# Two transfers for the first quarter of x, and another order of VectorE's work around the first q chunk, in a two-block fp32 kernel

## The chip, the cores and the metric

The kernel runs on one core of one Trainium2 chip. The metric is the device time of one execution in microseconds (us); three timed runs of the kernel before gave 728.14, 729.43 and 730.09 us, median 729.43.

## The reference, cut to what matters

Two transformer blocks over x of 256 rows and 1024 columns, all in fp32. The first block normalizes x and multiplies it by one wide matrix whose columns are q, k, v, u and gate values; q and k are then normalized per head of 64 columns:

```
h = rms_norm(x, attn_norm_w)                      # 256 x 1024
q, k, v, u, g = split(h @ w_in)                   # w_in: 1024 x 7168
q = rms_norm(q per head of 64, q_norm_w)          # k alike
a = diff_attention(q1, q2, k1, k2, v)             # softmax - lam * softmax, with a bias table
c = depthwise_conv(u_a * sigmoid(u_b), 31 taps)   # then layer norm and silu
x = x + (sigmoid(g_a) * (rms_norm(a) @ w_proj_attn) + sigmoid(g_b) * (c @ w_proj_conv)) @ w_out
x = x + (silu(gate) * up) @ w_down                # gate, up = rms_norm(x) @ w_gate_up
```

The second block (another attention, a linear recurrence and a second MLP) follows and is not touched by the change.

## The kernel before, in words

**Products.** Every fp32 product is made of three fast ones: the weight and the activation are each split in a rounded high part and a low part (what the rounding left), and TensorE adds high*high, low weight*high and high weight*low in PSUM. ScalarE makes a weight's high part (`split_high`, L618), and VectorE or GpSimd (called POOL in the rows) its low part, one subtraction of two SBUF tiles, `raw - w_hi` (`split_low`, L942, on VectorE; L599 on GpSimd).

**Units.** The weights are cut in chunks of 512 columns and each chunk in units of four k-tiles (512 x 512 values, a tile of 128x2048). The chunks come as u0, q0, k0, u1, v0, q1, ...; units 0 and 1 are u0, 2 and 3 are q0, 4 and 5 are k0, 6 and 7 are u1, 8 and 9 are v0. A unit costs TensorE 24 matmuls of 512 columns. Raw weights, high and low parts have three buffers each. `on_pool(u)` gives GpSimd the low parts of units 7 to 28 except 18; VectorE makes those of units 0 to 6 and the rest. The sums of a chunk stand in one of two PSUM buffers (`acc`), so the first unit of chunk c starts only when chunk c-2 has been taken out of it: unit 6 (u1) waits for the normalized q0 (`norm_qk("q", 0)`, L1006), unit 8 (v0) for the normalized k0.

**Order.** Each engine runs its own list of instructions, written out by step s: step s stands beside unit s, and each engine prepares unit s + 2 in it (`LEAD`). An engine never goes past an instruction that waits. `Q0` is step 4 (the q0 chunk is complete), `K0` is step 6.

**The first q chunk.** At step Q0 ScalarE squares the q0 sums, VectorE adds the squares per head (`tensor_reduce`, L1172), GpSimd scales these sums (L517) and raises them to the power -0.5 (L505, `qk_power`), and VectorE multiplies (`norm_qk`, L1006; it reads q from PSUM and the factors from SBUF). GpSimd's next instruction after that power is the low part of unit 7. The same follows for k0 at step K0, where GpSimd does `qk_power("k", 0)` ahead of the low part of unit 8.

**Conv taps.** In between, VectorE works off 31 taps x 8 channel tiles of the convolution, so many per step as `TAPS_AT` says (`conv_step`, L989 for the first tap of a tile, L995 for the others). A tap reads one tile from SBUF and the running sum from PSUM.

**VectorE's list around q0, before:** low part of unit 5, 8 taps (step 3); q0 sums, 4 taps, low part of unit 6 (step 4); q0 norm, 6 taps (step 5); k0 sums, 13 taps (step 6).

**The start.** x comes transposed, in quarters of two k-tiles (`x_quarter`, 260 KB each); SyncE (SP) issues the first and then the weight pieces of units 0 to 2 (one k-tile, 256 KB each), ScalarE's queue issues the very first weight piece and the other three quarters. ScalarE then rounds the two x tiles of the first quarter (L629), then the first two weight pieces (L623), and so on; TensorE starts a k-tile's matmuls as soon as both are there.

Of the kernel before, what the change touches and what calls it, by code (L numbers as in the profile page):

```python
# [14 lines left out]
P = 128  # L15
# [6 lines left out]
UK = 4  # L22
# [61 lines left out]
def build(nc, a, out):  # L84
# [14 lines left out]
    end = {key: last[c] + 1 for key, c in number.items()}  # L99
# [32 lines left out]


    CONV_OPS = TAPS * KT
    TAPS_AT = {3: 8, 4: 4, 5: 6, 6: 13, 7: 14, 8: 12, 9: 11, 10: 14, 11: 10, 12: 11, 13: 7, 14: 11, 15: 13, 16: 7, 17: 11, 18: 16, 19: 8, 20: 8, 21: 13, 22: 13, 23: 10, 24: 12, 25: 11, 26: 12}
    quota = {}
    done_ops = 0
    avail = {}
# [13 lines left out]
    with ExitStack() as ctx:  # L152
# [12 lines left out]
        def sem(name):  # L165
            return ctx.enter_context(nc.semaphore(name))
# [55 lines left out]
        x_t = sb("x_t", [P, KT, S + 4], at=x_at)  # L222
# [53 lines left out]


        raw_in = [sem(f"raw_in{i}") for i in range(RAW)]
        x_loaded = [sem(f"x_loaded{g}") for g in range(UK)]
        piece_in = [sem(f"piece_in{k}") for k in range(PIECED * UK)]  # L280
        x_summed, x_mean = sem("x_summed"), sem("x_mean")
        x_squared, gains_kept = sem("x_squared"), sem("gains_kept")
# [11 lines left out]
        stage_turned, stage_hi, stage_lo = sem("stage_turned"), sem("stage_hi"), sem("stage_lo")  # L294
# [108 lines left out]
        def x_quarter(eng, g):  # L403
            src = a["xt"].rearrange("(k p) s -> p k s", p=P)
            eng.dma_start(x_t[:, 2 * g:2 * g + 2, :], src[:, 2 * g:2 * g + 2, :]).then_inc(x_loaded[g], 16)
# [9 lines left out]
        @block.sync  # L415
        def _(sp):
            x_rows = a["x"].rearrange("b (t p) d -> p (b t) d", p=P)

            x_quarter(sp, 0)
            for u in range(PIECED):  # L420
                for kt in range(UK):
                    if u or kt:
                        piece(sp, u, kt)
            for u, (c, k0, nk, _, _) in enumerate(units):
                if u < PIECED:
                    continue
                _, _, w, col, pair, _, _ = chunks[c]
                n = w.shape[-1]
                if u >= RAW:
                    sp.wait_ge(w_hi_ready, u - RAW + 1)  # L430
                    sp.wait_ge(w_lo_pool if on_pool(u - RAW) else w_lo_dve, low_no[u - RAW])
                width = CW if pair is None else CW // 2
                for b in range(CW // width):
                    src = bass.AP(tensor=w.tensor, offset=w.offset + k0 * P * n + col + b * (pair or 0),
                                  ap=[[n, P], [P * n, nk], [1, width]])
                    sp.dma_start(raw[:, u % RAW, 0:nk, width * b:width * (b + 1)], src)\
                        .then_inc(raw_in[u % RAW], 16)
                if u == PIECED + 1:
                    sp.dma_start(vec_t[:, :, :], a["vectors"]).then_inc(vecs_loaded, 16)
                    sp.dma_start(onehot[:, :], a["bucket_onehot"]).then_inc(onehot_loaded, 16)  # L440
                    lam_src = bass.AP(tensor=a["lams"].tensor, offset=a["lams"].offset, ap=[[0, P], [1, 4 * HD]])
                    sp.dma_start(lam_in.rearrange("p a b -> p (a b)"), lam_src).then_inc(lam_loaded, 16)
                if READS <= u < READS + 4:
                    if u == READS:
                        sp.wait_ge(rel_stored, 16)
                    step = P // SHIFTS
                    for r in (2 * (u - READS), 2 * (u - READS) + 1):
                        src = bass.AP(tensor=rel_dram, offset=P - 1 - r,
                                      ap=[[RELS - step, SHIFTS], [RELS * SHIFTS, H], [1, S]])
                        sp.dma_start(bias[r:P:step, :, :], src).then_inc(bias_loaded, 16)  # L450
                if chunks[c][0] == "g" and chunks[c][1] in (0, 2) and k0 == 0:
                    i = chunks[c][1]
                    if i:
                        sp.wait_ge(qk_turned, 8)
                    gb = a["gate_b"]
                    src = bass.AP(tensor=gb.tensor, offset=gb.offset + (D if i else 0), ap=[[0, P], [1, D]])
                    dst = gate_bias_2 if i else gate_bias
                    sp.dma_start(dst.rearrange("p a b -> p (a b)"), src).then_inc(gate_bias_in[i // 2], 16)
                if u == begin["res", 0]:
                    sp.wait_ge(conv_lo_ready, 2)  # L460
                    sp.wait_ge(conv_hi_ready, 2)
                    sp.dma_start(x_res[:, :, :], x_rows).then_inc(x_reloaded, 16)
                if u == begin["res", 2]:
                    sp.wait_ge(pool_consts, 4)
                    for half in range(2):
                        for tile, w_g in ((wr_g, a["w_rg_2"]), (wi_g, a["w_ig_2"])):
                            ps = slice(HD * half, HD * half + HD)
                            src = w_g.rearrange("o (c b) i j -> b i (o c) j", b=2)[half]
                            sp.dma_start(tile[ps, :, ps], src).then_inc(lru_w_in, 16)
            o_rows = out.rearrange("b (t p) d -> p (b t) d", p=P)  # L470
            for i in range(2):
                for t in range(NT):
                    sp.wait_ge(added, 12 + 2 * i + t + 1)
                    cols = slice(CW * i, CW * (i + 1))
                    sp.dma_start(o_rows[:, t, cols], x_res[:, t, cols]).then_inc(stored, 16)
            sp.wait_ge(stored, 16 * 2 * NT)
# [129 lines left out]
        def _(act):  # L606
# [14 lines left out]
            def first_high(u, kt):  # L621
                act.wait_ge(piece_in[UK * u + kt], 16)
                nc.scalar.activation(w_hi[:, u, kt, :], raw[:, u, kt, :], ACT.Copy)\  # L623
                    .then_inc(first_hi if kt < UK - 1 else w_hi_ready, 1)

            def first_stage(g):
                act.wait_ge(x_loaded[g], 16)
                for kt in (2 * g, 2 * g + 1):
                    nc.scalar.activation(h_hi[:, kt, :], x_t[:, kt, 0:S], ACT.Copy, scale=x_t[:, kt, S:S + 1])\  # L629
                        .then_inc(stage_hi, 1)  # L630

# [11 lines left out]
                nc.scalar.activation(dst[:, 2 * g:2 * g + 2, :], aux[:, bank, :].rearrange("p (a b) -> p a b", a=2),  # L643
                                     ACT.Copy, scale=scale).then_inc(s_out, 1)

            first_stage(0)
            first_high(0, 0)
            first_high(0, 1)
            first_stage(1)
            first_high(0, 2)  # L650
# [287 lines left out]
        def _(dve):  # L938
# [6 lines left out]
            def first_low(u, kt):  # L945
                dve.wait_ge(*((first_hi, (UK - 1) * u + kt + 1) if kt < UK - 1 else (w_hi_ready, u + 1)))
                nc.vector.tensor_tensor(w_lo[:, u, kt, :], raw[:, u, kt, :], f(w_hi[:, u, kt, :]), ALU.subtract)\
                    .then_inc(first_lo if kt < UK - 1 else w_lo_dve, 1)

            def first_stage(g):  # L950
                dve.wait_ge(stage_hi, 2 * g + 2)
                for kt in (2 * g, 2 * g + 1):
                    nc.vector.scalar_tensor_tensor(out=h_lo[:, kt, :], in0=x_t[:, kt, 0:S], scalar=x_t[:, kt, S:S + 1],
                                                   in1=f(h_hi[:, kt, :]), op0=ALU.mult, op1=ALU.subtract)\
                        .then_inc(stage_lo, 1)
# [54 lines left out]
            def glu_product(i, c, t):  # L1010
                dve.wait_ge(sig_made, 2 * i + t + 1)
                if i:
                    dve.wait_ge(glu_turned, i)
                nc.vector.scalar_tensor_tensor(out=glu[:, t, :], in0=acc_of(c, t)[:, 0:256], scalar=rstd[:, 0, t:t + 1],
                                               in1=sig[:, t, :], op0=ALU.mult, op1=ALU.mult).then_inc(glu_made, 1)
# [37 lines left out]
                    scalar=gains[:, 0:1], in1=f(y_hi[:, 2 * g:2 * g + 2, :]), op0=ALU.mult,  # L1053
                    op1=ALU.subtract).then_inc(a_lo, 1)

            first_stage(0)
            first_low(0, 0)
            first_low(0, 1)
            first_stage(1)
            first_low(0, 2)  # L1060
# [15 lines left out]
            for s in range(NU + 1):  # L1076
# [139 lines left out]
                    split_low(s + LEAD)  # L1216
                ahead = 0
                for kind, i in QK:
                    if i < 2 and s == end[kind, i] + 1:
                        ahead = 0 if (kind, i) != ("q", 1) else min(2, quota[s] - early)  # L1220
                        for _ in range(ahead):
                            conv_step(taps_done)
                            taps_done += 1
                        norm_qk(kind, i)
# [3 lines left out]
                if s in ended and ended[s][0] == "u" and ended[s][1] > 1:  # L1228
                    for t in range(NT):
                        glu_product(ended[s][1], ended[s][2], t)  # L1230
                if s in (Q0, K1):
                    split_low(s + LEAD)
                if s == conv_last:
# [522 lines left out]
```

## Time and profile before

| | |
|---|---|
| median of three timed runs | 729.43 us (728.14 to 730.09) |
| profiled execution | 727.93 us, of which the span from the first to the last instruction is 726.2 us |
| TensorE busy | 719.7 us, 99% of the span |
| VectorE, ScalarE, GpSimd busy | 488.2 us, 390.8 us, 173.1 us |
| TensorE's granted clock | 1.00 of full speed |

In the rows of a timeline the first number is the start in us from the start of the span, the second the time taken (of all the merged instructions, where there is an "x6"); then come engine, line, operation, output and inputs. A bracket at the end gives the idle time of the engine before that row and what ended it. PE is TensorE, PEld its weight loads, DVE VectorE, ACT ScalarE, POOL GpSimd, SP SyncE. Where instructions of one engine follow each other without a wait, a start lies up to 0.08 us ahead of the end of the one before.

### The profile page before, as it was taken

How to read it: one execution, taken by the hardware profiler on the slowest of the kernel's cores; microseconds unless marked ns; L12 is line 12 of the kernel's file. 1: busy time of each engine (PE TensorE's matmuls, PEld its weight loads, DVE VectorE, ACT ScalarE, POOL GpSimd, SP SyncE). 2: the span in 40 equal slices, each digit the busy share in tenths (PEclk: the TensorE clock that was granted, in tenths of full speed). 3: DMA queues.
4: the chain of work that ended last, by engine and by line, in shares of the span. 5: the costliest groups of instructions: out<-in, count | busy, mean ns of one | idle time of the engine just before them, and what ended most of it. 6: DMA issues, size and time to landing. Idle time of an engine off the chain costs nothing.

```text
span 726.2 us, 9011 instructions
## 1 busy us (share of the span) xinstructions
PE 719.7 (99%) x3414; PEld 593.4 (82%) x3414; DVE 488.2 (67%) x660; ACT 390.8 (54%) x501; POOL 173.1 (24%) x113
## 2 busy tenths in 40 slices
PE   8999999999999999999999999999999999999998
PEld 7777888888888888888888888888888888888886
DVE  6899999999977555555556446669856565654532
ACT  7546676655884464444444435578745444543330
POOL 1298989989200030000000001142001000000000
PEclk9999999999999999999999999999999999999999
DMA  9876446544476556665655565543264555456540
GB/s 319 258 219 229 151 141 203 193 157 143 174 250 213 175 174 193 194 192 174 190 188 186 176 204 162 186 174 116 80 211 165 182 175 174 174 185 216 178 145 29
DMA packets 83819, 131.57 MB, mean 181 GB/s; under 512 B 4049, under 2 KB 37017, under 8 KB 83777
## 3 DMA queue, kind: packets, MB, share of 16 engines
q1 hardware_dynamic: 82544, 129.74, 54.3%
q10 hardware_dynamic: 1088, 1.06, 0.5%
q8 instruction: 27, 0.44, 0.2%
q0 software_dynamic: 144, 0.20, 0.2%
q14 instruction: 16, 0.12, 0.0%
HBM read 129.75 MB, written 1.25 MB: 180 GB/s over the span
## 4 chain that ended last, share of the span: by engine, by line
PE 95%; DVE 2%; ACT 1%; POOL 1%; DMA 1%; issue 0%; ACTq 0%
PE acc L1689 28%; PE acc L1691 28%; PE acc L1690 28%; PE aux L1366 4%; PE aux L1409 1%; PE acc L1673 1%; PE acc L1681 1%; PE acc L1677 1%; PE aux L1427 1%; ACT w_hi L618 1%; DMA x_t<-xt_dram 1%; PE aux L1455 0%; POOL qk_r L505 0%; POOL rstd L505 0%; DVE w_lo L942 0%
## 5 line engine op out<-in xcount | busy, mean ns | idle before, releaser
L942 DVE TENSOR_TENSOR w_lo<-raw,w_hi 128x2048 fp32r<-128x2048 f32 x96 | 217.6, 2269 | 119.9 <-ACT w_hi L618 119.9
L618 ACT ACTIVATE w_hi<-raw 128x2048 fp32r<-128x2048 f32 (+1 forms) x115 | 218.1, 1900 | 137.3 <-PE acc L1691 136.3
L1689 PE MATMUL acc<-w_hi,h_hi 128*128 128x512 f32 x616 | 245.5, 399 | 0.4 <-DVE tok L1006 0.4
L1691 PE MATMUL acc<-w_hi,h_lo 128*128 128x512 f32 x616 | 240.6, 391 | 0.0
L1690 PE MATMUL acc<-w_lo,h_hi 128*128 128x512 f32 x616 | 240.0, 390 | 0.0
L1689 PEld LDWEIGHTS acc<-w_hi,h_hi 128*128 128x128 f32 x616 | 115.8, 188 | 25.0 <-issue 1.4
L1691 PEld LDWEIGHTS acc<-w_hi,h_lo 128*128 128x128 f32 x616 | 115.6, 188 | 24.7
L1690 PEld LDWEIGHTS acc<-w_lo,h_hi 128*128 128x128 f32 x616 | 115.9, 188 | 22.5
L599 POOL TENSOR_TENSOR w_lo<-raw,w_hi 128x2048 fp32r<-128x2048 f32 x21 | 97.7, 4666 | 1.5 <-ACT w_hi L618 1.5
L995 DVE SCALAR_TENSOR_TENSOR aux<-glu_t,vec_t,aux 128x256 f32<-128x256 f32 x232 | 93.6, 481 | 0.0
L505 POOL TENSOR_TENSOR rstd<-ms,nhalf 128x2 f32<-128x2 f32 x4 | 10.7, 2674 | 323.8 <-DVE ms L976 311.0
L1689 PE MATMUL acc<-w_hi,m_hi 128*128 128x512 f32 x208 | 81.2, 390 | 0.0
L1691 PE MATMUL acc<-w_hi,m_lo 128*128 128x512 f32 x208 | 81.0, 389 | 0.0
L1690 PE MATMUL acc<-w_lo,m_hi 128*128 128x512 f32 x208 | 80.9, 389 | 0.0
L1691 PEld LDWEIGHTS acc<-w_hi,m_lo 128*128 128x128 f32 x208 | 39.0, 188 | 8.1
L1690 PEld LDWEIGHTS acc<-w_lo,m_hi 128*128 128x128 f32 x208 | 39.1, 188 | 8.1
L1689 PEld LDWEIGHTS acc<-w_hi,m_hi 128*128 128x128 f32 x208 | 39.1, 188 | 8.0
L643 ACT ACTIVATE m_hi<-aux 128x512 fp32r<-128x512 f32 x27 | 15.3, 597 | 54.5 <-PE aux L1366 54.5
L1689 PE MATMUL acc<-w_hi,y_hi 128*128 128x512 f32 x96 | 38.2, 398 | 0.2 <-issue 0.2
L1691 PE MATMUL acc<-w_hi,y_lo 128*128 128x512 f32 x96 | 37.5, 391 | 0.0
L1690 PE MATMUL acc<-w_lo,y_hi 128*128 128x512 f32 x96 | 37.4, 390 | 0.0
L968 DVE TENSOR_TENSOR m_lo<-aux,m_hi 128x512 fp32r<-128x512 f32 x27 | 17.9, 688 | 16.8 <-ACT m_hi L643 16.8
(223 smaller groups left out, 671.3 us busy)
## 6 DMA issues: line engine op xcount, KB each, us to landing
raw<-w_in_dram SPq DMA_DIRECT2D x29, 1024.0 KB, 5.2
raw<-w_down_dram SPq DMA_DIRECT2D x26, 1024.0 KB, 5.0
raw<-w_gate_up_dram SPq DMA_DIRECT2D x44, 512.0 KB, 4.9
raw<-w_up_dram SPq DMA_DIRECT2D x16, 1024.0 KB, 5.5
raw<-w_out_dram SPq DMA_DIRECT2D x8, 1024.0 KB, 5.1
raw<-w_in_dram SPq DMA_DIRECT2D x12, 512.0 KB, 4.8
raw<-w_proj_attn_dram SPq DMA_DIRECT2D x4, 1024.0 KB, 5.1
raw<-w_proj_conv_dram SPq DMA_DIRECT2D x4, 1024.0 KB, 5.1
```

The source lines that it names most:

```text
L505: nc.gpsimd.tensor_tensor(out_, in_, nhalf[:, 0:in_.shape[1]], ALU.pow).then_inc(s_out, 1)
L599: nc.gpsimd.tensor_tensor(w_lo[:, u % SPLIT, 0:nk, :], raw[:, u % RAW, 0:nk, :], f(w_hi[:, u % SPLIT, 0:nk, :]), ALU.subtract).then_inc(w_ ...
L618: nc.scalar.activation(w_hi[:, u % SPLIT, 0:nk, :], raw[:, u % RAW, 0:nk, :], ACT.Copy)\
L643: nc.scalar.activation(dst[:, 2 * g:2 * g + 2, :], aux[:, bank, :].rearrange("p (a b) -> p a b", a=2), ACT.Copy, scale=scale).then_inc(s_o ...
L942: nc.vector.tensor_tensor(w_lo[:, u % SPLIT, 0:nk, :], raw[:, u % RAW, 0:nk, :], f(w_hi[:, u % SPLIT, 0:nk, :]), ALU.subtract).then_inc(w_ ...
L968: nc.vector.tensor_tensor(lo[:, 2 * g:2 * g + 2, :], aux[:, bank, :].rearrange("p (a b) -> p a b", a=2), f(hi[:, 2 * g:2 * g + 2, :]), ALU ...
L995: nc.vector.scalar_tensor_tensor(out=conv_acc(ct) if tap < TAPS - 1 else conv[:, ct, :], in0=glu_t[:, ct, tap:tap + S], scalar=vcol(R_CONV ...
L1366: return nc.tensor.transpose(out_, in_, ident[:, :])
L1409: mm = nc.tensor.matmul(aux[:, SCORE_BANK[m], off:off + K], q_t[ps, hd, P * qb:P * (qb + 1)], k_t[ps, hd, 0:K], start=True, stop=True)
L1689: nc.tensor.matmul(o, x_h, w_hi[:, slot, j, :], start=begin_, stop=False)
L1690: nc.tensor.matmul(o, x_h, w_lo[:, slot, j, :], start=False, stop=False)
L1691: mm = nc.tensor.matmul(o, x_l, w_hi[:, slot, j, :], start=False, stop=end_)
```

## The change

The first x quarter comes as two transfers of one k-tile each, both from SyncE, each with its own semaphore, and ScalarE rounds the first weight piece between the two x tiles (VectorE's low parts follow the same order). `TAPS_AT` moves the 8 taps of step 3 to steps 4 and 5, so that the q0 sums stand ahead of all taps; the q0 norm moves from step 5 to step 4, ahead of the low part of unit 6.

VectorE's list around q0, after: low part of unit 5 (step 3); q0 sums, 8 taps, q0 norm, low part of unit 6 (step 4); 10 taps (step 5); k0 sums, 13 taps (step 6).

```diff
-    TAPS_AT = {3: 8, 4: 4, 5: 6, 6: 13, 7: 14,
+    TAPS_AT = {3: 0, 4: 8, 5: 10, 6: 13, 7: 14,
...
-        x_loaded = [sem(f"x_loaded{g}") for g in range(UK)]
+        x_first = [sem("x_first0"), sem("x_first1")]
+        x_loaded = [None, *(sem(f"x_loaded{g}") for g in range(1, UK))]
...
-            x_quarter(sp, 0)
+            xt_tiles = a["xt"].rearrange("(k p) s -> p k s", p=P)
+            for kt in range(2):
+                sp.dma_start(x_t[:, kt, :], xt_tiles[:, kt, :]).then_inc(x_first[kt], 16)
...
@@ ScalarE
-            def first_stage(g):
-                act.wait_ge(x_loaded[g], 16)
-                for kt in (2 * g, 2 * g + 1):
+            def first_stage(g, tiles=(0, 1)):
+                if g:
+                    act.wait_ge(x_loaded[g], 16)
+                for kt in (2 * g + j for j in tiles):
+                    if g == 0:
+                        act.wait_ge(x_first[kt], 16)
                     nc.scalar.activation(h_hi[:, kt, :], x_t[:, kt, 0:S], ACT.Copy, scale=x_t[:, kt, S:S + 1])\
                         .then_inc(stage_hi, 1)
...
-            first_stage(0)
+            first_stage(0, (0,))
             first_high(0, 0)
+            first_stage(0, (1,))
             first_high(0, 1)
...
@@ VectorE
-            def first_stage(g):
-                dve.wait_ge(stage_hi, 2 * g + 2)
-                for kt in (2 * g, 2 * g + 1):
+            def first_stage(g, tiles=(0, 1)):
+                for kt in (2 * g + j for j in tiles):
+                    dve.wait_ge(stage_hi, kt + 1)
...
-            first_stage(0)
+            first_stage(0, (0,))
             first_low(0, 0)
+            first_stage(0, (1,))
             first_low(0, 1)
...
                 for kind, i in QK:
-                    if i < 2 and s == end[kind, i] + 1:
+                    if i < 2 and s == end[kind, i] + 1 and s != Q0 + 1:
...
+                if s == Q0:
+                    norm_qk("q", 0)
                 if s in (Q0, K1):
                     split_low(s + LEAD)
```

## Rows read from the trace of the kernel before

**Rows 1.** The page: busy time by engine, and the granted clock in 40 slices.
```profile
PE 719.7 (99%) x3414; PEld 593.4 (82%) x3414; DVE 488.2 (67%) x660; ACT 390.8 (54%) x501; POOL 173.1 (24%) x113
...
PEclk9999999999999999999999999999999999999999
```

**Rows 2.** The list of TensorE's waits: total us, times, longest.
```profile
PE aux L1366 <- POOL ident L483: 1.6, 1, 1.6
PE acc L1673 <- ACT w_hi L623: 0.8, 1, 0.8
PE acc L1689 <- DVE tok L1006: 0.4, 1, 0.4
```

**Rows 3.** The chain that ended last, its first four pieces: start us, us, what.
```profile
0.79 3.64 DMA x_t<-xt_dram
...
4.46 0.91 ACT h_hi L629 x2
5.36 0.53 ACT w_hi L623
...
6.03 0.70 PE acc L1673 x2
```

**Rows 4.** The DMA issues: KB each, us to landing; the first weight piece.
```profile
raw<-w_in_dram ACTq DMA_DIRECT2D x1, 256.0 KB, 3.9
```

**Rows 5.** The timeline of the start: the last piece of unit 0.
```profile
9.18 0.63 ACT L623 ACTIVATE w_hi<-raw 128x512 fp32r<-128x512 f32 x1 [0.88 <-DMA raw<-w_in_dram]
...
10.25 0.62 PE L1673 MATMUL acc<-w_hi,h_hi 128*128 128x512 f32 x2
```

**Rows 6.** VectorE's timeline, from the first taps to the k0 sums.
```profile
31.39 0.99 DVE L989 TENSOR_SCALAR aux<-glu_t,vec_t 128x256 f32<-128x256 f32 x2
...
34.64 1.27 DVE L1172 TENSOR_REDUCE qk_ss<-qk_square 128x8 f32<-128x512 f32 x2
...
37.39 2.28 DVE L942 TENSOR_TENSOR w_lo<-raw,w_hi 128x2048 fp32r<-128x2048 f32 x1
39.72 1.29 DVE L1006 TENSOR_TENSOR tok<-acc,qk_r 128x512 f32<-128x512 f32 x2
40.93 2.44 DVE L995 SCALAR_TENSOR_TENSOR aux<-glu_t,vec_t,aux 128x256 f32<-128x256 f32 x6
43.28 1.27 DVE L1172 TENSOR_REDUCE qk_ss<-qk_square 128x8 f32<-128x512 f32 x2
```

**Rows 7.** GpSimd's timeline over the q0 and k0 powers and the low parts.
```profile
36.03 0.65 POOL L517 TENSOR_SCALAR qk_ss<-qk_ss,qk_e 128x8 f32<-128x8 f32 x2 [7.87 <-DVE qk_ss L1172]
36.76 2.93 POOL L505 TENSOR_TENSOR qk_r<-qk_ss,nhalf 128x16 f32<-128x16 f32 x1
39.67 4.63 POOL L599 TENSOR_TENSOR w_lo<-raw,w_hi 128x2048 fp32r<-128x2048 f32 x1
...
48.24 9.30 POOL L599 TENSOR_TENSOR w_lo<-raw,w_hi 128x2048 fp32r<-128x2048 f32 x2
```

**Rows 8.** TensorE's timelines: first matmul of unit 6, first weight load of unit 8.
```profile
41.07 0.50 PE L1689 MATMUL acc<-w_hi,h_hi 128*128 128x512 f32 x1 [0.37 <-DVE tok L1006]
...
53.02 0.19 PEld L1689 LDWEIGHTS acc<-w_hi,h_hi 128*128 128x128 f32 x1 [0.28 <-issue]
```

**Rows 9.** ScalarE's timeline: the high part of unit 7.
```profile
35.35 1.92 ACT L618 ACTIVATE w_hi<-raw 128x2048 fp32r<-128x2048 f32 x1 [2.15 <-PE acc L1691]
```

**Rows 10.** Timelines later on: a high part on ScalarE, then its low part on GpSimd.
```profile
100.88 1.91 ACT L618 ACTIVATE w_hi<-raw 128x2048 fp32r<-128x2048 f32 x1
...
102.87 4.66 POOL L599 TENSOR_TENSOR w_lo<-raw,w_hi 128x2048 fp32r<-128x2048 f32 x1 [0.46 <-ACT w_hi L618]
```

**Rows 11.** Timelines of VectorE and GpSimd: the attention's tiny `st_mix` product, twice.
```profile
91.06 4.66 POOL L599 TENSOR_TENSOR w_lo<-raw,w_hi 128x2048 fp32r<-128x2048 f32 x1
...
93.69 2.04 DVE L1130 SCALAR_TENSOR_TENSOR st_mix<-st_rec,small,st_sum 128x2 f32<-128x2 f32 x1
...
108.55 0.22 DVE L1130 SCALAR_TENSOR_TENSOR st_mix<-st_rec,small,st_sum 128x2 f32<-128x2 f32 x1
```

More of the change, by code:

```diff
@@ L134, in build @@
     CONV_OPS = TAPS * KT
-    TAPS_AT = {3: 8, 4: 4, 5: 6, 6: 13, 7: 14, 8: 12, 9: 11, 10: 14, 11: 10, 12: 11, 13: 7, 14: 11, 15: 13, 16: 7, 17: 11, 18: 16, 19: 8, 20: 8, 21: 13, 22: 13, 23: 10, 24: 12, 25: 11, 26: 12}
+    TAPS_AT = {3: 0, 4: 8, 5: 10, 6: 13, 7: 14, 8: 12, 9: 11, 10: 14, 11: 10, 12: 11, 13: 7, 14: 11, 15: 13, 16: 7, 17: 11, 18: 16, 19: 8, 20: 8, 21: 13, 22: 13, 23: 10, 24: 12, 25: 11, 26: 12}
     quota = {}
```

## The prediction

> **What bounds the kernel now.** I read the page first: TensorE is busy 99% of the span at the full granted clock [rows 1]. So the time is TensorE's work, which the change leaves alone, plus the few places where it waits. The list of its waits comes next [rows 2]: near the change lie 0.8 us ahead of the very first product and 0.4 us for the q0 norm; the longest wait of all is the 1.6 us at the start of the span. The chain that ended last shows why the first product stands at 6.03: x lands at 4.43, ScalarE rounds two x tiles, then the first weight piece [rows 3]. Last come the timelines of VectorE, GpSimd and ScalarE between 29 and 54 us [rows 6, 7, 9]. The reader is to see there that VectorE has no idle time worth naming from 31.39 to 43.28, and that what it does last in that stretch, the k0 sums, starts GpSimd's k0 power, which GpSimd follows with the low part of unit 8. That low part is the first of the two at 48.24, each 4.65 us, and ends at 52.89. Unit 8's first weight load stands at 53.02, after a gap of 0.28 us that the view can only call issue [rows 7, 8]. I read that gap as a wait for GpSimd. So a TensorE that comes earlier to unit 8 gains nothing, unless VectorE's k0 sums come earlier too. Whatever delays VectorE ahead of the k0 sums delays unit 8 one for one, and everything behind it.
>
> **The start.** The edit lets the first weight piece be rounded after one x tile. That piece lands at 0.79 + 3.9 = 4.69 [rows 3, 4]; before, its rounding began at about 5.27 (ahead of 5.36 in the chain, the pieces overlap). If half a quarter lands no earlier than the whole one (4.43), one x tile takes half of 0.91 and the rounding starts near 4.91, 0.4 us earlier; at best it starts at 4.69, 0.58 earlier. But k-tile 3's weight piece arrives only for 9.18, is rounded by 9.81, and TensorE used it at 10.25 [rows 5]. With 0.14 us from rounding to matmul (5.89 to 6.03) [rows 3], TensorE can come 0.30 us earlier there. One more issue on SyncE's queue ahead of the pieces costs between nothing and the 0.4 to 0.5 us of an issue. Bounds for the gain: 0 and 0.58; I take 0.30, because k-tile 3's arrival is set by data that the edit does not make smaller. It moves everything below earlier alike, since the norm of x, the gates and the splits of units 5 to 7 all follow TensorE. I give the next times on the old clock and subtract 0.30 at the end.
>
> **The q0 sums move ahead of the taps.** They start at 31.39 instead of 34.64 [rows 6] and take 1.27, so end at 32.66. From the end of the sums to the end of the power GpSimd took 35.91 to 39.69, 3.78 us [rows 6, 7]; the power now ends at 36.44. The eight taps (31.39 to 34.64, 3.25 us) stand behind the sums and end at 35.91. VectorE then waits about 0.55 us for the power, where it had no wait before. The norm starts at 36.47 instead of 39.72. So far the edit does what it says: by the norm alone unit 6 could go on behind unit 5, without the 0.37 us of [rows 8].
>
> **What stands behind the norm.** The norm gives way to the next instruction after 1.21 us (39.72 to 40.93) [rows 6]: VectorE reaches the low part of unit 6 at 37.68. Behind the earlier power, GpSimd's next instruction is the low part of unit 7. It needs that unit's high part, which ScalarE finishes at 35.35 + 1.92 = 37.27 and which TensorE's unit 4 releases, so it does not move [rows 9]. GpSimd answers such a release in 0.08 us (102.79 to 102.87) [rows 10] and starts at 37.35. Before, the two low parts missed each other: VectorE's ended at 39.67, GpSimd's started at 39.67 [rows 6, 7]. Now GpSimd's starts 0.33 us ahead of VectorE's, and both want two SBUF tiles at once.
>
> What that does can be read elsewhere in this trace. The `st_mix` product, which also reads two SBUF tiles on VectorE, takes 0.22 us alone (at 108.55), but 2.04 us when it starts at 93.69 under a GpSimd low part that runs from 91.06 to 95.72: it ends at 95.73 [rows 11]. So it stood still until GpSimd was done. I take the same for the low part of unit 6, which reads two SBUF tiles as well. Taps and the norm read one SBUF tile (the other is in PSUM); the six taps at 40.93 ran under a GpSimd low part without any such stretch [rows 6, 7].
>
> The Trainium skill speaks against the change here: "SBUF — State Buffer", section "Who interferes with whom", says that a VectorE instruction with two SBUF inputs and a GpSimd instruction that reads SBUF exclude each other for the whole instruction, and that whichever issues first wins. The rows [rows 11] agree for a tile of two columns (2.04 us for 0.22); that a subtraction of 2048 columns is held in the same way no row here shows. By the rule the time would be +4.5 us, as in the sum below; if only the tiny tile were held up, it would be that of the first rival, +0.25.
>
> **The sum.** GpSimd holds until 37.35 + 4.65 = 42.00. The low part of unit 6 then takes 2.28 and ends at 44.28. TensorE, ready for unit 6 at 40.70, starts it near 44.3 instead of 41.07. Behind it on VectorE stand ten taps at 0.392 us (six in 40.93 to 43.28), from 44.20 to 48.12; the k0 sums start at 48.12 instead of 43.28, 4.84 us late. GpSimd has long been free (42.00), so its k0 scaling, power and low part of unit 8 follow at the old distances [rows 7] and end 4.84 us late. TensorE comes from unit 6 to unit 8 in 12.0 us (41.07 to 53.02), at 56.3, and waits another 1.5 us, until 57.9. From there on all engines are late alike: GpSimd and VectorE by 4.84, TensorE too. SyncE's weight transfers that wait for the low part of unit 6 are 4.6 us late as well, but ScalarE uses that data only behind TensorE's unit 6, so this is hidden. Sum: +4.84 for the blocked low part, -0.30 for the start: +4.5 us. The extremes: if VectorE's blocked instruction had lost only the overlap with no restart, 0.1 to 0.2 less; with the start at 0 or 0.58, +4.8 or +4.3. Nothing in [rows 11] allows a blocked instruction to run on at part speed.
>
> Against the profiled execution (727.93, span 726.2 and 1.7 around it) this gives 732.4 us. That execution lies 1.5 us under the median of the timed runs; on the median, 729.43 + 4.5 = 733.9. I predict 733.9, 0.6% slower.
>
> **Rivals.**
> - *VectorE takes the port first.* It decides if the low part of unit 6 starts before that of unit 7, thus if the norm ends 0.33 us earlier or unit 7's high part comes 0.33 us later than I worked out. The taps alone end at 35.91, so without any wait for the power the low part of unit 6 would be asked for at 37.1, ahead of 37.35: a power that ends half a microsecond earlier would do. Against it: power and scaling repeat within 0.1 us for k0 (44.55 to 48.24) [rows 6, 7]. GpSimd then starts at 39.96 and ends at 44.6, before the k0 sums end at 45.1, hidden. VectorE is late by its wait alone, 0.55, so unit 8 by 0.55 - 0.30: +0.25 us, 729.7. Not slower by anything that can be measured. Chance 0.11.
> - *The gap at 53.02 is no wait for GpSimd*, and the two low parts do not collide: then TensorE keeps the 0.37 at unit 6, perhaps the 0.28 at unit 8, and the 0.30 of the start: -0.95 us, 728.5. For it: the view names issue, not GpSimd. Against it: the low part's end and the load lie 0.13 apart. Chance 0.04.
> - *TensorE's clock falls in the new wait.* 3.6 us of idle is more than the longest wait of this trace, 1.6 [rows 2]. If the clock fell to its lower level (1.2 of 2.4 GHz) for all of unit 6, its 6.5 us would double; 1.5 us of that hide in the wait at unit 8; +4.5 + 5.0 = +9.5, 738.9 at worst, and some 736 for a part of the unit. Against it: the clock stood at 1.00 in every slice, the idle at the start included. The Trainium skill, "TensorE: Matmul & The Clock Gate", section "HAM oscillation", warns of idle gaps that lower the clock; no row here shows it. Chance 0.04.
>
> **How the numbers follow.** The blocked low part has 0.81 of the chance; its own range, from the start's bounds and from the base (727.93 or 729.43, the timed runs 2 us apart), is 732.2 to 735.3. About 0.77 of all chance lies in it, so the range reaches into the first rival and to the clock's beginning: 729.4 to 735.6. What a measurement here can tell from no change is 0.3%, 2.2 us. Slower by more: 0.81 + 0.04 = 0.85. The first two rivals hold 0.15, both within 0.3% by their times; 0.02 of that I give to faster, for the second rival at its most, and 0.13 to within.
>
> **What the profile after would show.** Right: the q0 norm at 36.2 or so; the low part of unit 6 drawn at 6 to 6.5 us instead of 2.28, ending 2.2 us behind GpSimd's low part of unit 7; first matmul of unit 6 near 44.0 and of unit 8 near 57.6; the first product of all at 5.5. Wrong: a low part of unit 6 of 2.28 us with GpSimd's drawn longer (the first rival), a unit 8 that starts ahead of the end of its low part (the second), or matmuls of unit 6 at twice their time (the third). The prediction fails if the 0.33 us between the two low parts are not there.

## The result, and the profile after

The changed kernel takes 733.10 us (median of four runs, 732.64 to 733.47) against 728.78 for the kernel before (four runs, 727.78 to 730.09). The ratio is 1.006, 95% interval 1.0043 to 1.0078: slower, by about 4.3 us. The forecast was +4.5 us and 733.9. The profiled execution took 733.47 with a span of 731.7, 5.5 us more than the span before. The 44 runs of the kernel before that were timed beside the experiments lie in two groups, 25 at 727.6 to 728.0 us and 19 at 729.4 to 730.4, and the profiled run (727.93) is of the lower one, so that 4.3 stands between the medians and 5.5 between the profiles.

The page of the kernel after, to be held against [rows 1]: TensorE's busy time grew by 2.6 us although its work is the same, and one slice (the third) has a granted clock below full.

```profile
PE 722.3 (99%) x3414; PEld 595.4 (81%) x3414; DVE 492.8 (67%) x660; ACT 391.1 (53%) x501; POOL 173.5 (24%) x113
...
PEclk9989999999999999999999999999999999999999
```

The list of TensorE's waits of the kernel after (total us, times, longest). Of [rows 2] the wait for the q0 norm is gone, and a wait for a low part nine times as long stands in its place; the wait ahead of the first product is gone too, and two shorter ones stand ahead of the products of k-tiles 1 and 2 (0.38 and 0.17).

```profile
PE acc L1699 <- DVE w_lo L949: 3.6, 1, 3.6
PE aux L1376 <- POOL ident L486: 1.6, 1, 1.6
PE acc L1683 <- ACT w_hi L626: 0.5, 2, 0.4
```

VectorE's timeline of the kernel after, which answers to [rows 6]:

```profile
31.67 1.27 DVE L1180 TENSOR_REDUCE qk_ss<-qk_square 128x8 f32<-128x512 f32 x2
32.85 0.99 DVE L996 TENSOR_SCALAR aux<-glu_t,vec_t 128x256 f32<-128x256 f32 x2
...
36.76 1.29 DVE L1013 TENSOR_TENSOR tok<-acc,qk_r 128x512 f32<-128x512 f32 x2 [0.57 <-POOL qk_r L508]
37.96 6.42 DVE L949 TENSOR_TENSOR w_lo<-raw,w_hi 128x2048 fp32r<-128x2048 f32 x1
44.31 4.00 DVE L1002 SCALAR_TENSOR_TENSOR aux<-glu_t,vec_t,aux 128x256 f32<-128x256 f32 x10
48.22 1.27 DVE L1180 TENSOR_REDUCE qk_ss<-qk_square 128x8 f32<-128x512 f32 x2
```

GpSimd's timeline of the kernel after, which answers to [rows 7]:

```profile
33.79 2.93 POOL L508 TENSOR_TENSOR qk_r<-qk_ss,nhalf 128x16 f32<-128x16 f32 x1
37.62 4.62 POOL L602 TENSOR_TENSOR w_lo<-raw,w_hi 128x2048 fp32r<-128x2048 f32 x1 [0.89 <-ACT w_hi L621]
49.59 0.64 POOL L520 TENSOR_SCALAR qk_ss<-qk_ss,qk_e 128x8 f32<-128x8 f32 x2 [7.36 <-DVE qk_ss L1180]
...
53.18 4.71 POOL L602 TENSOR_TENSOR w_lo<-raw,w_hi 128x2048 fp32r<-128x2048 f32 x1
```

GpSimd's low part of unit 7 starts at 37.62, VectorE's of unit 6 at 37.96, 0.34 us later. The first takes its usual 4.62 and ends at 42.24; the second is drawn at 6.42 instead of 2.28 and ends at 44.38, 2.14 behind GpSimd's. No view names this as a wait: VectorE is drawn busy, and its busy time on the page is 4.6 us longer than before (492.8 to 488.2). The k0 sums start at 48.22 instead of 43.28, and GpSimd's low part of unit 8 ends at 57.89 instead of 52.89.

TensorE's rows of the kernel after, which answer to [rows 8]: the first matmul of unit 6 and the first of unit 8 (the thirteenth product of high parts from the turning of q at 49.8).

```profile
44.53 0.76 PE L1699 MATMUL acc<-w_hi,h_hi 128*128 128x512 f32 x1 [3.56 <-DVE w_lo L949]
...
58.90 0.39 PE L1699 MATMUL acc<-w_hi,h_hi 128*128 128x512 f32 x1
```

The table by stretches of the kernel after (busy us of each engine, granted clock, DMA share, GB/s). The clock column is what to look at: in the wait, without a matmul since 40.97, it falls from 1.00 to 0.50, the lower of the two levels (1.2 of 2.4 GHz), and stays there until some 49.8, through the first half of unit 6, whose matmuls stand 0.43 us apart instead of 0.23.

```profile
42.00:43.00 1.00, 0.00 (x0) 0.00 (x0) 1.00 (x1) 1.00 (x2) 0.24 (x1) 1.00 0.00 0
43.00:44.00 1.00, 0.00 (x0) 0.00 (x0) 1.00 (x1) 0.89 (x1) 0.00 (x0) 0.50 0.00 0
44.00:45.00 1.00, 0.47 (x1) 0.50 (x2) 1.00 (x3) 0.00 (x0) 0.00 (x0) 0.50 0.00 0
...
49.00:50.00 1.00, 1.00 (x5) 0.70 (x4) 1.00 (x3) 0.00 (x0) 0.31 (x2) 0.59 1.15 266
50.00:51.00 1.00, 1.00 (x10) 0.96 (x9) 1.00 (x4) 0.56 (x1) 0.92 (x2) 1.00 1.05 227
```

The start after, on ScalarE and TensorE, answers to [rows 3] and [rows 5]: the x tile and the first weight piece are rounded 1 us earlier than before, but the next pieces are awaited until 6.48, 8.27 and 9.32. TensorE begins at 5.06 instead of 6.03 and then waits for the pieces of k-tiles 1 and 2.

```profile
3.51 0.51 ACT L635 ACTIVATE h_hi<-x_t 128x256 fp32r<-128x256 f32 x1 [0.94 <-DMA x_t<-xt_dram]
4.29 0.63 ACT L626 ACTIVATE w_hi<-raw 128x512 fp32r<-128x512 f32 x1 [0.26 <-DMA raw<-w_in_dram]
...
6.48 0.63 ACT L626 ACTIVATE w_hi<-raw 128x512 fp32r<-128x512 f32 x1 [1.16 <-DMA raw<-w_in_dram]
...
8.27 0.63 ACT L626 ACTIVATE w_hi<-raw 128x512 fp32r<-128x512 f32 x1 [0.37 <-DMA raw<-w_in_dram]
9.32 0.63 ACT L626 ACTIVATE w_hi<-raw 128x512 fp32r<-128x512 f32 x1 [0.42 <-DMA raw<-w_in_dram]
...
5.06 0.88 PE L1683 MATMUL acc<-w_hi,h_hi 128*128 128x512 f32 x2
...
7.25 0.70 PE L1683 MATMUL acc<-w_hi,h_hi 128*128 128x512 f32 x2 [0.38 <-ACT w_hi L626]
...
9.05 0.70 PE L1683 MATMUL acc<-w_hi,h_hi 128*128 128x512 f32 x2 [0.17 <-ACT w_hi L626]
```

### The profile page after: what moved, and what is told of

It reads as the page before. It is cut to its first block, busy times and chain, and to the rows that moved or that the text cites. A ratio compares the mean times of both kernels' runs of the same rounds, so it can differ in the third digit from the quotient of the medians.

```text
span 731.7 us, 9012 instructions
## 1 busy us (share of the span) xinstructions
PE 722.3 (99%) x3414; PEld 595.4 (81%) x3414; DVE 492.8 (67%) x660; ACT 391.1 (53%) x501; POOL 173.5 (24%) x113
## 4 chain that ended last, share of the span: by engine, by line
PE 95%; DVE 2%; DMA 1%; ACT 1%; POOL 0%; issue 0%; SPq 0%; ACTq 0%
PE acc L1699 28%; PE acc L1701 28%; PE acc L1700 28%; PE aux L1376 4%; DVE w_lo L949 1%; PE aux L1419 1%; DMA raw<-w_in_dram 1%; PE aux L1437 1%; PE acc L1683 1%; PE acc L1691 1%; PE acc L1687 1%; PE aux L1465 0%; POOL qk_r L508 0%; PE aux L1479 0%; ACT w_hi L621 0%
## 5 line engine op out<-in xcount | busy, mean ns | idle before, releaser
L949 DVE TENSOR_TENSOR w_lo<-raw,w_hi 128x2048 fp32r<-128x2048 f32 x96 | 221.8, 2312 | 119.9 <-ACT w_hi L621 119.9
```

The source lines that it names most:

```text
L949: nc.vector.tensor_tensor(w_lo[:, u % SPLIT, 0:nk, :], raw[:, u % RAW, 0:nk, :], f(w_hi[:, u % SPLIT, 0:nk, :]), ALU.subtract).then_inc(w_ ...
```

## The experiments

All ratios are to the kernel before, run on the same chip in the same rounds. "Start" is the span's time of unit 3's first matmul (22.86 in the profile before, 23.13 after), "unit 8" that of its first load or matmul (53.02 and 58.90).

| run | median us | ratio, 95% interval | span | start | unit 8 |
|---|---|---|---|---|---|
| start's edit alone | 728.14 | 0.9998 (0.9988 to 1.0008) | 726.3 | 23.02 | 53.20 |
| order around q0 alone | 733.86 | 1.0074 (1.0050 to 1.0098) | 731.8 | 22.76 | 58.95 |
| after, low part of unit 6 ahead of the norm | 728.15 | 0.9995 (0.9984 to 1.0006) | 726.4 | 23.14 | 53.18 |
| after, GpSimd waits | 728.67 | 1.0003 (0.9992 to 1.0015) | 727.0 | 23.19 | 53.87 |
| after, PSUM operand | 728.71 (a single run) | - | 727.0 | 23.11 | 53.80 |
| after, TensorE kept busy | 733.16 | 1.0059 (1.0039 to 1.0079) | 731.6 | 23.55 | 58.41 |
| fewer taps ahead of the k0 sums | 727.56 | 0.9991 (0.9978 to 1.0004) | 725.7 | 22.59 | no wait |
| the same, and the new order of rounding | 727.54 | 0.9983 (0.9973 to 0.9993) | 725.5 | 22.32 | no wait |

### Each half of the change alone

The start's edit alone: the diff's parts for SyncE, ScalarE and the start of VectorE, with these lines as before.

```diff
-    TAPS_AT = {3: 0, 4: 8, 5: 10, 6: 13,
+    TAPS_AT = {3: 8, 4: 4, 5: 6, 6: 13,
...
-                    if i < 2 and s == end[kind, i] + 1 and s != Q0 + 1:
+                    if i < 2 and s == end[kind, i] + 1:
...
-                if s == Q0:
-                    norm_qk("q", 0)
```

> The kernel before with the start's edit alone (two transfers for the first x quarter, first weight piece rounded between the two x tiles); VectorE's order around q0 is that of before. Theory: the extra transfer lets ScalarE's queue overtake, so the weight pieces of k-tiles 1 and 2 land later than before (they were awaited until 6.48 and 8.27 us in the kernel after, 7.68 for k-tile 2 in the one before); unit 3 starts near 23.13 instead of 22.86 and the time is 0 to 0.4 us longer than before. Rival (the prediction): unit 3 starts near 22.56 and the time is 0.3 us shorter. Either way far from the 4.3 us of the whole change.

It measures the same as before. Unit 3 starts at 23.02, 0.16 us later than before, not 0.30 earlier, and the pieces are awaited until 6.47, 8.15 and 9.06. The waits at unit 6 and unit 8 are those of before.

The order around q0 alone (the other half of the diff, on the kernel before):

> The kernel before with VectorE's new order around q0 alone; the start is that of before. Theory: the low part of unit 6 stands still behind GpSimd's low part of unit 7: drawn at 6.3 to 6.5 us, ending 2.1 to 2.3 us behind GpSimd's; unit 6 starts near 44.2, TensorE's clock may fall in that wait; 4 to 5.5 us slower than before. Rival: the start's edit carries part of the loss; then well under 4 us.

The interval of its ratio, 1.0050 to 1.0098, holds the ratio of the whole change, 1.006. VectorE's and GpSimd's rows of it show the collision again, without the start's edit: 37.59 + 6.46 = 44.05, 2.16 behind 37.25 + 4.64 = 41.89.

```profile
36.38 1.29 DVE L1006 TENSOR_TENSOR tok<-acc,qk_r 128x512 f32<-128x512 f32 x2 [0.57 <-POOL qk_r L505]
37.59 6.46 DVE L942 TENSOR_TENSOR w_lo<-raw,w_hi 128x2048 fp32r<-128x2048 f32 x1
...
37.25 4.64 POOL L599 TENSOR_TENSOR w_lo<-raw,w_hi 128x2048 fp32r<-128x2048 f32 x1 [0.90 <-ACT w_hi L618]
```

So the whole loss belongs to the order around q0.

### Who reads first

One swap in the kernel after:

```diff
-                if s == Q0:
-                    norm_qk("q", 0)
                 if s in (Q0, K1):
                     split_low(s + LEAD)
+                if s == Q0:
+                    norm_qk("q", 0)
```

> The kernel after with one swap: VectorE makes the low part of unit 6 ahead of the q0 norm, all else as in the kernel after (sums ahead of the taps, ten taps in step 5, the start's edit). Theory (the port): the low part of unit 6 runs from 36.2 to 38.5, GpSimd's low part of unit 7, asked for at 37.6, waits about 0.9 us for it and is drawn at 5.5 us; no wait at unit 6, unit 8 near 53.3; within 0.6 us of the kernel before, 4 us faster than the kernel after. Rival (the sums' and taps' new places cost VectorE's queue the time, the low part only shows it): still 3 us or more slower than before.

The loss is gone (0.9995). The sums and the taps have the places of the kernel after, so it is not these that cost. VectorE's low part now runs first and keeps its 2.28; GpSimd's, asked for 1.5 us later, is the one that stands still, until the other ends at 38.39 (5.30 instead of 4.65), which nobody waits for. VectorE and GpSimd in this run:

```profile
36.11 2.28 DVE L949 TENSOR_TENSOR w_lo<-raw,w_hi 128x2048 fp32r<-128x2048 f32 x1
38.31 1.28 DVE L1013 TENSOR_TENSOR tok<-acc,qk_r 128x512 f32<-128x512 f32 x2
...
37.63 5.30 POOL L602 TENSOR_TENSOR w_lo<-raw,w_hi 128x2048 fp32r<-128x2048 f32 x1 [0.90 <-ACT w_hi L621]
```

TensorE no longer waits at unit 6, and at unit 8 the gap in its weight loads is 0.83 us instead of 0.28. Its list of waits now names what I had only inferred from the gap of 0.28 in [rows 8]:

```profile
PE acc L1699 <- POOL w_lo L602: 0.4, 1, 0.4
```

The prediction's first rival, made by hand:

```diff
                 if u < NU and on_pool(u):
                     nk = units[u][2]
                     pool.wait_ge(w_hi_ready, u + 1)
+                    if u == 7:
+                        pool.wait_ge(w_lo_dve, low_no[6])
```

> The kernel after, and GpSimd waits for the low part of unit 6 before it begins that of unit 7; VectorE's order is that of the kernel after. This is the prediction's first rival brought about. Theory: the low part of unit 6 takes 2.3 us (38.0 to 40.2), GpSimd's runs from 40.3 to 44.9, under the k0 sums' end near 45.4; VectorE keeps only its wait of 0.57 us for the power; unit 8 near 53.9, 0.6 to 1.0 us slower than before, 3.5 us faster than the kernel after, TensorE's clock at 1.00. Rival (the order on VectorE costs, whoever reads first): as slow as the kernel after.

VectorE's order is that of the kernel after to the last instruction, with the same wait for the power; only GpSimd starts later (40.44, for 4.66). The low part of unit 6 takes 2.28, the k0 sums start at 44.13 and unit 8 at 53.87. The span is 0.8 us over that of before, as VectorE's wait of 0.56 and the later start make it; by the ratio that can't be told from no change. So a wait added on an engine took some 4 us off the time (1.006 to 1.0003).

### Is it the second SBUF operand?

```diff
-                nc.vector.tensor_tensor(w_lo[:, u % SPLIT, 0:nk, :], raw[:, u % RAW, 0:nk, :],
-                                        f(w_hi[:, u % SPLIT, 0:nk, :]), ALU.subtract).then_inc(w_lo_dve, 1)
+                other = again(aux[:, 3, :], 4) if u == 6 else f(w_hi[:, u % SPLIT, 0:nk, :])
+                nc.vector.tensor_tensor(w_lo[:, u % SPLIT, 0:nk, :], raw[:, u % RAW, 0:nk, :], other, ALU.subtract)\
+                    .then_inc(w_lo_dve, 1)
```

> The kernel after with one operand changed: for unit 6 VectorE subtracts an unused PSUM bank (512 columns, read four times) in place of the high part in SBUF, at the same place and of the same size, so the low part of unit 6 holds other values. Theory (two SBUF inputs meet GpSimd's reads): it no longer stands still, 2.3 us from 38.0 to 40.3, while GpSimd's low part of unit 7 runs from 37.6 at its usual 4.65; no wait at unit 6; k0 sums near 44.1, unit 8 near 53.9. Rival (any long VectorE instruction is slowed while GpSimd works, or VectorE waits for something else there): still 6.4 us, unit 6 near 44.5.

VectorE and GpSimd in this run:

```profile
37.95 2.27 DVE L950 TENSOR_TENSOR w_lo<-raw,aux 128x2048 fp32r<-128x2048 f32 x1
...
37.62 4.71 POOL L602 TENSOR_TENSOR w_lo<-raw,w_hi 128x2048 fp32r<-128x2048 f32 x1 [0.91 <-ACT w_hi L621]
```

The same instruction, of the same size, in the same place, 0.33 us behind the same GpSimd instruction: with one operand from PSUM it takes 2.27 and GpSimd's 4.71. So it is the second SBUF operand that makes the two low parts exclude each other; the later one stands still until the earlier one is all but done. The Trainium skill, "SBUF — State Buffer", section "Who interferes with whom", says this, and the runs agree in all four arrangements: GpSimd first (6.42 and 6.46 us on VectorE), VectorE first (5.30 on GpSimd), one after the other (2.28, 4.66), one operand outside SBUF (2.27, 4.71).

The rows also show a GpSimd instruction with two SBUF inputs that does not hold VectorE. The q0 power (inputs of 128x16) runs from 36.76 to 39.69 in the kernel before, and the low part of unit 6 starts under it at 37.39 and takes its 2.28 [rows 6, 7]. In the run with the swap that low part starts at 36.11, under this power:

```profile
33.80 2.93 POOL L508 TENSOR_TENSOR qk_r<-qk_ss,nhalf 128x16 f32<-128x16 f32 x1
```

So "for the whole instruction" is more than these rows bear out for the power; why it does not hold VectorE no run here shows.

### The clock in the wait

```diff
+                if s == 6:
+                    pe.wait_ge(rel_kept, 1)
+                    idle_turns(32)
                 if s >= PIECED:
                     wait_stationary(c, k0 + nk)
```

> The kernel after, and TensorE does 32 transposes of the identity into an unused PSUM bank ahead of its waits for unit 6 (about 3.5 us, the length of the wait). What the fall of TensorE's clock adds by itself. Theory: the clock stays at 1.00, unit 6 takes 6.5 us, unit 8 waits for GpSimd's low part and starts near 58.0 instead of 58.9; the time is 0.5 to 1 us shorter than that of the kernel after, still 3.5 us or more over before. Rival (the clock's fall is hidden under the wait at unit 8): as slow as the kernel after. A second rival (the fall carries most of the loss): within 2 us of before.

With the wait filled by transposes the clock stays at 1.00 throughout, unit 6 takes full speed again, and TensorE then waits 1.37 us at unit 8, as the prediction had drawn it:

```profile
41.25 3.66 PE L1376 MATMUL aux<-ident 128*128 128x128 f32 x32
45.00 0.47 PE L1702 MATMUL acc<-w_hi,h_hi 128*128 128x512 f32 x1
...
58.44 0.47 PE L1702 MATMUL acc<-w_hi,h_hi 128*128 128x512 f32 x1 [1.37 <-POOL w_lo L602]
```

This run's start came 0.4 us later than that of the kernel after (low part of unit 5 at 29.87 instead of 29.46). On the same footing its unit 8 starts 0.87 us earlier. At the end the span is 0.1 us shorter for a start 0.4 us later, thus 0.5 on the same footing. The times alone do not show this gain: the ratio, 1.0059, is that of the whole change, as the rival had it. The four timed runs of the kernel after point the same way as the traces: their spans are 730.9, 731.2, 731.5 and 731.7 us at mean granted clocks of 1.000, 0.998, 0.998 and 0.995, 0.8 us from end to end, with whatever else differed between them. So the fall of the clock, where it comes, costs about 0.5 us and hardly more than 0.8; it does not carry the loss.

### A version without either wait

The kernel before with the sums first, the low part of unit 6 ahead of the norm, and four taps moved behind the k0 sums:

```diff
-    TAPS_AT = {3: 8, 4: 4, 5: 6, 6: 13,
+    TAPS_AT = {3: 0, 4: 8, 5: 6, 6: 17,
...
-                    if i < 2 and s == end[kind, i] + 1:
+                    if i < 2 and s == end[kind, i] + 1 and s != Q0 + 1:
...
                 if s in (Q0, K1):
                     split_low(s + LEAD)
+                if s == Q0:
+                    norm_qk("q", 0)
```

> The kernel before with its old start, the q0 sums ahead of the taps, eight taps, the low part of unit 6 ahead of the q0 norm, and then six taps instead of ten ahead of the k0 sums (four move behind them, into step 6). Theory: no collision, GpSimd's low part of unit 7 waits about 1 us for VectorE's; no wait at unit 6; the k0 sums start when ScalarE has squared k0, near 41.7 instead of 43.28, so GpSimd's low part of unit 8 ends near 51.4 and unit 8 does not wait either, near 52.4 instead of 53.02; 0.5 to 0.7 us shorter span than before, hardly more than the noise. Rival: the taps moved into step 6 delay the k0 norm or later steps and the gain is given back.

Both waits are gone: the k0 sums start at 41.30, and TensorE goes through 53 us without a gap. The span is 0.5 us under that of before, the ratio can't be told from 1. The rival was partly right. Gaps in the weight loads of this run, further on, are where some of it went back: the u1 turn at 62.44 (none before) and the q1 norm at 92.07 (0.33 before). The lead over the kernel before is 1.10 us ahead of both (58.50 to 59.60), 0.82 behind the first (71.21 to 72.03) and 0.39 behind the second (92.07 to 92.46).

```profile
62.44 0.42 PEld L1368 LDWEIGHTS aux<-ident,glu 128*128 128x128 f32 x4 [0.49 <-issue]
...
92.07 0.19 PEld L1691 LDWEIGHTS acc<-w_hi,h_hi 128*128 128x128 f32 x1 [0.76 <-DVE tok L1006]
```

The same, and at the start the new order of rounding with the quarter of x left whole (ScalarE: x tile 0, weight piece 0, x tile 1, weight piece 1; VectorE alike):

> The kernel of the run with fewer taps and, at the start, the first weight piece rounded between the two x tiles with the quarter left as one transfer. Theory (the second transfer, not the new order of rounding, made the pieces late): the pieces land as before (k-tile 2 near 7.7, k-tile 3 near 9.2), unit 3 starts near 22.55, 0.3 us earlier than before; all in all 0.8 to 1.0 us less than before. Rival: the new order of rounding itself makes the start late, unit 3 near 23.1.

Unit 3 starts at 22.32, 0.27 us earlier than without this edit and 0.54 earlier than before; the pieces of k-tiles 2 and 3 are awaited until 7.23 and 8.81 and that of k-tile 1 not at all. Part of such a difference is only when x landed, so I count from ScalarE's first x tile:

```profile
4.28 0.51 ACT L629 ACTIVATE h_hi<-x_t 128x256 fp32r<-128x256 f32 x1 [1.67 <-DMA x_t<-xt_dram]
...
22.32 0.48 PE L1693 MATMUL acc<-w_hi,h_hi 128*128 128x512 f32 x1
```

That is 18.04 us to unit 3. In the three kernels with the old start it is 18.40 each time (4.46 to 22.86, 4.36 to 22.76, 4.19 to 22.59). So the new order of rounding is worth 0.36 us with the quarter left whole, near the 0.30 that the prediction gave the whole edit; with the second transfer, which all six other kernels with this order of rounding have, unit 3 starts at 23.02 or later.

The ratio is 0.9983, interval 0.9973 to 0.9993: 0.2% faster than before, some 1.2 us by the ratio and 0.7 by the span. The 1.2 is for the most part a matter of spread: the ten runs lie between 727.22 and 728.15, while 11 of the 19 runs of before lie above 729.3, and four of the ten of the run with fewer taps do. The ten runs each of the start's edit alone, of the swap and of GpSimd's wait spread as little (0.6 to 0.8 us). So the narrow spread goes with the new order of rounding; why, no trace here shows.

## Why the prediction was right, and where not

**The collision: right, in place and size.** GpSimd's low part was to start 0.33 us ahead of VectorE's; it was 0.34. VectorE's was to end at 44.28 on the old clock, 2.28 behind GpSimd's; it ended 2.14 behind. The k0 sums were to be 4.84 late; they are 4.94 late, of which 0.27 is the start, so 4.67. The row on which it rested, a tiny product standing still for 2.04 us [rows 11], held for one of 2048 columns. Of the 0.17 by which the sum's 4.84 was too high, 0.14 is that a held instruction ends 2.14 behind GpSimd's end instead of its own 2.28.

**Unit 8 as the place where it counts: right.** I had read the unnamed gap at 53.02 as a wait for GpSimd's low part; the runs with the swap, with GpSimd's wait and with TensorE kept busy all show it by name, and in each unit 8 follows the k0 sums: 53.18 for 43.42, 53.87 for 44.13, 58.41 for 48.69, 9.7 to 9.8 us apart every time. The second rival falls.

**The start: wrong in sign.** The step that failed is the term -0.30, with its reason that the arrival of k-tile 3's piece is set by data that the edit does not make smaller, and with bounds from 0 to 0.58 that left out a loss. It looked at k-tile 3 alone, and of the price of the extra issue, between nothing and 0.4 to 0.5, it took nothing. Measured in the profiles: unit 3 starts at 23.02 to 23.19 in five kernels with the edit and at 23.55 in a sixth; in three kernels with the old start it does so at 22.59 to 22.86. Against the profile before that is +0.16 to +0.33, once +0.69. What was rounded first did come 1 us earlier (4.29), and the first product came at 5.06, ahead even of the 5.5 foreseen. But k-tile 1's piece, never awaited before, is now awaited until 6.2 to 7.2, and k-tile 2's, in the profile after, until 8.27 instead of 7.68; there TensorE comes at 9.05, 0.16 later than before:

```profile
8.89 0.62 PE L1673 MATMUL acc<-w_hi,h_hi 128*128 128x512 f32 x2
```

The issues show a likely reason. Before, SyncE issued its first weight piece just ahead of ScalarE's three x quarters:

```profile
1.29 6.18 SPq L413 DMA_DIRECT2D raw<-w_in_dram  x11
...
1.36 1.55 ACTq L405 DMA_DIRECT2D x_t<-xt_dram  x3
```

After, the extra issue puts it 0.42 us later, behind the first of them:

```profile
1.71 6.00 SPq L414 DMA_DIRECT2D raw<-w_in_dram  x11
...
1.32 1.50 ACTq L406 DMA_DIRECT2D x_t<-xt_dram  x3
```

The queues' bytes between 1.5 and 4.5 us of the span show what follows: q1 is SyncE's queue, with the pieces, q10 ScalarE's. Before:

```profile
q1 hardware_dynamic: 457, 0.46, 52.9%
q10 hardware_dynamic: 303, 0.29, 32.2%
```

and after:

```profile
q1 hardware_dynamic: 294, 0.27, 45.9%
q10 hardware_dynamic: 452, 0.45, 42.6%
```

The shares are turned round: by 4.5 us SyncE's queue has moved 0.19 MB less and ScalarE's 0.16 MB more, x quarters that nobody needs yet. It is so in all six kernels with the two transfers (0.27 to 0.30 MB on SyncE's queue) and in none of the four without (0.45 to 0.47). The turned order of issue is in the same six kernels and in none of the four; whether it is that or the smaller transfers that turns the shares so far, no run here tells apart.

**The third rival came true in part.** I gave the falling clock 0.04 and 736 for a part of the unit. It fell, in the profile of the whole change and in that of the order alone. The reason against it, a clock that stood through the idle at the start, spoke of a wait of 1.58 us, and this one was 3.56. Twelve matmuls at 0.43 instead of 0.23 us are 2.4 us, of which 1.4 hid in the wait at unit 8, as the prediction had drawn it; unit 8 came 1.0 us later than GpSimd's low part would have let it (58.90 to 57.89). Of its lateness of 5.85 us there, 0.35 came back by the end, in waits that I did not follow one by one.

**The sum.** -0.30 became about +0.27 and +4.84 became +4.67, together +4.9; the timed run of the kernel after whose clock stayed at 1.000 has a span 4.7 us over that of the profile before, the profiled one, with the lowest clock, 5.5. Between the medians it is 4.3. That the forecast of +4.5 lies so near is partly luck: its start was 0.57 too low and its clock term was nothing, and the spread of the runs of before (2.3 us) took about as much off again. The upper end of the range of the blocked low part, 735.3, does not follow from the terms given for it: 729.43 + 4.8 is 734.2.

## What to carry to other kernels

Before moving a two-operand SBUF instruction on VectorE, lay GpSimd's timeline beside it: whichever of two overlapping low parts started first kept the other standing, at no loss if the one that waits has slack, and at 4.7 us here because it stood at the head of a queue. Such a wait has no entry in any list; it shows as an instruction drawn at several times its usual duration. And a gain in a place where TensorE waits 0.4 us is worth at most that, and nothing while the next wait stays where it is, so follow the chain behind it (here sums, power, low part, unit 8) before counting it.

## What the runs showed of the hardware that I had not expected

- Cutting one transfer in two, with the same bytes, put the queue's next issue 0.42 us later and turned the shares of two queues round (0.46 to 0.29 MB became 0.27 to 0.45 by 4.5 us). The next piece on that queue, there by 5.80 before, was awaited until 6.16 to 7.20.
- A GpSimd power over 128x16 (2.93 us), with both inputs in SBUF, did not hold a VectorE low part that started under it (2.28 us); a GpSimd low part held it (6.42).
- In TensorE's wait of 3.56 us its granted clock went to 0.50 and stayed there until 49.8, 5.3 us into the matmuls that followed; in the waits of up to 1.6 us it stayed at 1.00.
